# Memory norm beside the qkv projection, memory keys and values computed inside the delta rule

**Trace summary.** How to read it: one execution, slowest core, us unless ns; L and a number is a source line. 1 busy time by engine, 2 the same in 40 slices (tenths; PEclk the granted TensorE clock), 3 DMA queues, 4 the chain that set the end, 5 groups by cost and what they waited for, 6 DMA issues and landing times.

```text
span 1583.1 us, 26897 instructions; the slowest of 8 cores (1564.1 to 1583.1 us)
## 1 busy us (share of the span) xinstructions
PE 1290.1 (81%) x9736; PEld 723.8 (46%) x9736; DVE 678.3 (43%) x1735; ACT 539.4 (34%) x1133; POOL 143.3 (9%) x146
## 2 busy tenths in 40 slices
PE   2789369998577776897768465994999999999997
PEld 1333134554466664463444254442555544555543
DVE  2344534431377776364322499562222222222255
ACT  3444432434466664233212366332111100111122
POOL 4000021000433330000000000000000000010000
PEclk9999669999655555898889776997999999999999
DMA  9954142000511010842772886764443400443022
GB/s 240 154 130 95 31 69 27 2 1 5 88 22 22 22 16 8 218 144 52 153 166 69 176 236 188 228 199 67 64 64 41 53 1 1 64 65 39 0 107 108
DMA packets 117391, 135.97 MB, mean 86 GB/s; under 512 B 20110, under 2 KB 96094, under 8 KB 117231
## 3 DMA queue, kind: packets, MB, share of 16 engines
q1 hardware_dynamic: 62351, 100.17, 22.8%
q0 software_dynamic: 54912, 34.10, 16.5%
HBM read 150.91 MB, written 18.58 MB: 107 GB/s over the span
## 4 chain that ended last, share of the span: by engine, by line
PE 69%; DMA 10%; DVE 10%; issue 5%; ACT 4%; SPq 1%; POOL 0%; DVEq 0%; ACTq 0%; POOLq 0%
PE ps L385 36%; PE ps L2340 10%; PE ps L386 5%; PE ps L1041 3%; DVE Kt_at L2124 2%; DMA u_d<-upad_bu 2%; PE ps L1297 2%; DMA xin_b<-x_p 2%; PE ps L769 1%; DMA SA_ds<-sdel 1%; PE ps L446 1%; DVE msm_at L1989 1%; DMA qb_qb<-q_d 1%; DMA SB_ds<-sdel 1%; PE ps L2190 1%
## 5 line engine op out<-in xcount | busy, mean ns | idle before, releaser
L385 PE MATMUL ps<-hT_m,wsl_m 128*128 128x512 bf16 (+1 forms) x840 | 176.0, 349 | 3.5 <-ACT zT_m L1246 3.5
L2331 DVE TENSOR_TENSOR aT_f<-ps,sgf_f 128x416 bf16<-128x416 f32 (+1 forms) x110 | 64.7, 588 | 258.3 <-PE ps L386 258.3
L2322 ACT ACTIVATE sgf_f<-ps 128x416 f32<-128x416 f32 (+1 forms) x110 | 56.6, 515 | 330.0 <-PE ps L386 330.0
L2340 PE MATMUL ps<-wdn_f,aT_f 128*128 128x512 bf16 (+1 forms) x748 | 162.1, 379 | 3.4 <-DVE aT_f L2331 2.1
L385 PE MATMUL ps<-hT_m,wg_f 128*128 128x416 bf16 (+1 forms) x770 | 153.5, 340 | 12.1 <-DMA wu_f<-w_up 12.1
L385 PE MATMUL ps<-hT_m,wu_f 128*128 128x416 bf16 (+1 forms) x770 | 153.2, 339 | 0.0
L2340 PEld LDWEIGHTS ps<-wdn_f,aT_f 128*128 128x128 bf16 (+1 forms) x748 | 71.7, 97 | 93.6 <-issue 8.8
L385 PEld LDWEIGHTS ps<-hT_m,wg_f 128*128 128x128 bf16 x770 | 75.5, 98 | 72.0 <-issue 13.6
L385 PEld LDWEIGHTS ps<-hT_m,wsl_m 128*128 128x128 bf16 x840 | 71.6, 100 | 78.2 <-issue 15.2
L385 PEld LDWEIGHTS ps<-hT_m,wu_f 128*128 128x128 bf16 x770 | 75.7, 98 | 59.9 <-issue 1.4
L2349 DVE TENSOR_TENSOR x_x<-ps,x_x 128x512 f32<-128x512 f32 (+1 forms) x68 | 46.7, 688 | 73.1 <-PE ps L2340 73.1
(11 more groups left out here) (371 smaller groups left out, 2391.1 us busy)
## 6 DMA issues: line engine op xcount, KB each, us to landing
Kt_at<-cmk SPq DMA_DIRECT2D x32, 512.0 KB, 5.5
Vt_as<-cmv SPq DMA_DIRECT2D x32, 512.0 KB, 5.5
Z_bu<-u_d SPq DMA_DIRECT2D x64, 135.0 KB, 3.4
xin_b<-x_p SPq DMA_DIRECT2D x16, 512.0 KB, 11.6
xr_xr<-x_p SPq DMA_DIRECT2D x16, 512.0 KB, 4.3
y_p<-x_x SPq DMA_DIRECT2D x16, 512.0 KB, 2.6
wdn_f<-w_down POOLq DMA_DIRECT2D x4, 1408.0 KB, 16.2
wg_f<-w_gate POOLq DMA_DIRECT2D x10, 512.0 KB, 8.0
```

Source lines behind the costliest of these rows:

```text
L385: pe.e.matmul(out, lhsT=lhs(kc), rhs=rhs(kc), start=(kc == 0), stop=False)
L2322: act.e.activation(out=sgf[q % 3][:, 0:n], in_=ps[2 * (q % 3)][:, 0:n], func=AF.Silu).then_inc(*up("act_f", "sg", q))
L2331: dve.e.tensor_tensor(out=aT[:, f, t0:t0 + n], in0=ps[2 * (q % 3) + 1][:, 0:n], in1=sgf[q % 3][:, 0:n], op=ALU.mult).then_inc(*up("dve_f", ...
L2340: ins = pe.e.matmul(ps[6 + half][:n, :], lhsT=aT[:, k, t * 128:t * 128 + n], rhs=wdn[half][:, k, :], start=(k == 0), stop=(k == 10))
```

**Old kernel.**

- time, median of 3 runs: 1582.24 us (1578.06 to 1584.27)
- profiled execution: 1585.05 us, span of its slowest core 1583.1 us
- cores: 1564.1 to 1583.1 us, mean granted TensorE clock 0.857 to 0.864
- TensorE busy: 1290.1 us (81%)
- VectorE, ScalarE, GpSimd busy: 678.3, 539.4, 143.3 us
- chain that ended last: PE 69%, DMA 10%, DVE 10%, issue 5%, ACT 4%

**Reference program.**

```python
def parallel_mixer(h, ...):
    p = h @ w_in
    ...                                   # conv group, short conv, q/k/v, gated delta rule, z gate
    o, s_new = gated_delta_chunked(q, k, v, g, beta, s0)
    ...
    y = jnp.concatenate([c, d], axis=-1) @ w_out
    return y, new_conv_buf, new_sc_buf, s_new

def memory_kv(mem, norm_mem_kv, w_mk, w_mv):
    m = rms_norm(mem, norm_mem_kv)                        # (256, 1024) per core
    k = (m @ w_mk).reshape(bsz, n_mem, MEM_HEADS, MEM_HD) # returned, and attended to
    v = (m @ w_mv).reshape(bsz, n_mem, MEM_HEADS, MEM_HD)
    return k, v

def memory_attend(h, mem_k, mem_v, w_mq, w_mo):
    q = (h @ w_mq).reshape(...)
    s = einsum('blhd,bmhd->bhlm', q, mem_k) * (MEM_HD ** -0.5)
    o = einsum('bhlm,bmhd->blhd', softmax(s), mem_v)
    return o.reshape(...) @ w_mo

def decoder_layer(x, ...):
    x = x + parallel_mixer(rms_norm(x, norm_mix), ...)
    x = x + memory_attend(rms_norm(x, norm_mem_q), mem_k, mem_v, w_mq, w_mo)
    x = x + swiglu(rms_norm(x, norm_ffn), w_gate, w_up, w_down)
```

**Patch.** The memory norm (squares, means, scaling, 16 transposes, two evictions) moves into the qkv projection's steps 3 to 13. The 16 groups of memory keys and values move into the delta rule: one after step 1 of tiles 1 to 12 and one after step 3 of tiles 2, 5, 8 and 11, through the one PSUM bank that also takes the first product of each tile. Each result is evicted by ScalarE one step later and stored; the transposed keys go to a new DRAM tensor. The stage that held them loads the keys back from there and the values back from the output, cast to bf16, and then has 40 groups of the query projection with a state update after every second one. The output weights are loaded near the end of the delta rule instead of at its start, since they share buffers with the memory weights, which are loaded there now.

```diff
     otp = B.t([16, 1536], F32, "otp")
+    mem_in = B.t([128, 1024], F32, "memin")
+    mT = Alloc(nc, off_gam, off_junk, "mt").t([128, 8, 256], BF16, "mT")
...
     of = B.t([128, 512], F32, "of")
+    kmb = [B.t([128, 256], BF16, "kmb%d" % i) for i in range(2)]
+    mob = [Alloc(nc, off_nxn + i * 2048, off_hT, "mo%d" % i).t([128, 512], F32, "mob") for i in range(2)]
+    wk = [Alloc(nc, off_hT + 4 * TT * 2 + i * 8192, off_cT, "wk%d" % i).t([128, 8, 512], BF16, "wk") for i in
+          range(2)]
     Be = Alloc(nc, off_junk, off_nxn, "e")
...
-    min_ = [B.t([128, 1024], F32, "min%d" % i) for i in range(2)]
     B = Alloc(nc, off_zs, off_zs + 16384, "ds2")
...
                 pe_q2(pe, step - 2)
+            if step in (7, 12):
+                norm_transpose(pe, JKV + step // 12, 128)
         pe.wait_ge(*on("dve_q", "pre", 59))
...
                 act_q2(act, step - 2)
+            if step in (3, 8):
+                mem_ready(act, step // 8)
+                norm_square(act, JKV + step // 8, mem_in[:, :], 128)
+            if step in (4, 9):
+                norm_root(act, JKV + step // 9, 128)
+            if step == 13:
+                act.wait_ge(*on("dve_n", "xn", JKV + 1))
+                norm_evict_act(act, JKV + 1, 128, 128, mT)
         for b in range(3):
...
                 dve_q1(dve, step - 1)
+            if step in (3, 8):
+                norm_mean(dve, JKV + step // 8, 128)
+            if step in (5, 10):
+                mem_ready(dve, step // 10)
+                norm_scale(dve, JKV + step // 10, mem_in[:, :], 128)
+            if step == 11:
+                dve.wait_ge(*on("dve_n", "xn", JKV + 1))
+                norm_evict_dve(dve, JKV, 128, 0, mT)
...
     def sp_qkv(sp):
+        sp.e.dma_start(out=gam[:], in_=pr_d[:, PR_GKV:PR_GKV + 1024]).then_inc(*up16("gam", 1))
+        sp.e.dma_start(out=mem_in[:], in_=mem[0:128, :]).then_inc(*up16("mem", 0))
         sp.e.dma_start(out=ss_in[:, :], in_=ssc[:, :]).then_inc(*up16("ssin"))
         sp.e.dma_start(out=nsc_s[:, 0:2, :],
                        in_=ssc.rearrange("(s j) c -> s j c", j=3)[:, 1:3, :]).then_inc(*up16("out"))
+        sp.wait_ge(*on("dve_n", "xn", JKV))
+        sp.e.dma_start(out=mem_in[:], in_=mem[128:256, :]).then_inc(*up16("mem", 1))
         sp.wait_ge(*on("act_q", "otp", 2))
...
             pe.wait_ge(*on("dve_d", "YT", t - 1))
+        done = [u for u, (a, x) in enumerate(KSLOT) if a < t]
+        if done:
+            pe.wait_ge(*on("act_kv", "ev", done[-1]))
         for h in range(4):
...
     DK = range(-5, 5 * (NT + 2))
+    KVL = [(w_mk, mk_p, 0), (w_mk, mk_p, 1), (w_mv, mv_p, 0), (w_mv, mv_p, 1)]
+    KU = []
+    for li in range(4):
+        KU.extend([("m", li * 2), ("m", li * 2 + 1)])
+        if li < 2:
+            KU.extend([("k", li * 4 + i) for i in range(4)])
+    KSLOT = sorted([(a, 1) for a in range(1, 13)] + [(a, 3) for a in (2, 5, 8, 11)])
+
+    def kv_at(a, x):
+        return KSLOT.index((a, x)) if (a, x) in KSLOT else None
+
+    def kv_li(u):
+        kind, i = KU[u]
+        return i // 2 if kind == "m" else i // 4
+
+    def pe_kv(pe, u):
+        kind, i = KU[u]
+        li = kv_li(u)
+        if u == 0:
+            normed(pe, JKV + 1)
+        if u >= 1:
+            pe.wait_ge(*on("act_kv", "ev", u - 1))
+        pe.wait_ge(*on("wk%d" % (li % 2), li))
+        if kind == "m":
+            mt = i % 2
+            mm8(pe, ps[0][:, :], lambda kc: mT[:, kc, mt * 128:(mt + 1) * 128],
+                lambda kc: wk[li % 2][:, kc, :]).then_inc(*up("pe_kv", "u", u))
+        else:
+            c4 = i % 4
+            mm8(pe, ps[0][:, 0:256], lambda kc: wk[li % 2][:, kc, c4 * 128:(c4 + 1) * 128],
+                lambda kc: mT[:, kc, :]).then_inc(*up("pe_kv", "u", u))
+        C.up("pe_kv", 0, ("w", li))
+
+    def act_kv(act, u):
+        kind, i = KU[u]
+        act.wait_ge(*on("pe_kv", "u", u))
+        if kind == "m":
+            if i >= 2:
+                act.wait_ge(*on("st_mo%d" % (i % 2), i - 2))
+            act.e.activation(out=mob[i % 2][:], in_=ps[0][:, :], func=AF.Copy).then_inc(*up("act_kv", "ev", u))
+        else:
+            if i >= 2:
+                act.wait_ge(*on("st_km%d" % (i % 2), i - 2))
+            act.e.activation(out=kmb[i % 2][:], in_=ps[0][:, 0:256], func=AF.Copy).then_inc(*up("act_kv", "ev", u))
+
+    def sp_kv(sp, u):
+        kind, i = KU[u]
+        sp.wait_ge(*on("act_kv", "ev", u))
+        if kind == "m":
+            wd, od, half = KVL[i // 2]
+            mt = i % 2
+            sp.e.dma_start(out=od[mt * 128:(mt + 1) * 128, half * 512:(half + 1) * 512],
+                           in_=mob[i % 2][:]).then_inc(*up16("st_mo%d" % (i % 2), i))
+        else:
+            sp.e.dma_start(out=km_d[i], in_=kmb[i % 2][:]).then_inc(*up16("st_km%d" % (i % 2), i))
 
     def ok(t):
         return 0 <= t < NT
...
+                pe_kv(pe, kv_at(a, x))
 
     def act_delta(act):
         for k in DK:
...
             if ok(a - 2) and x >= 2:
                 act_chain(act, a - 2, x)
+            if kv_at(a, x - 1) is not None:
+                act_kv(act, kv_at(a, x - 1))
             if ok(a + 1):
                 act_decay(act, a + 1, x)
 
...
             if ok(a + 1):
                 pool_decay(pool, a + 1, x)
+            if (a, x) in ((7, 0), (10, 0)):
+                li = a // 3
+                pool.wait_ge(*on("pe_kv", "w", li - 2))
+                load3(pool, wk[li % 2][:, :, :], w_mv, (li - 2) * 512, 512, "wk%d" % (li % 2), li)
+            if (a, x) in ((13, 0), (14, 0)):
+                pool.wait_ge(*on("pe_kv", "w", a - 11))
+                load3(pool, wo[a - 13][:, :, :], w_out, (a - 13) * 512, 512, "wo%d" % (a - 13))
 
     def sp_delta(sp):
         sp.wait_ge(*on("gdd"))
         sp.wait_ge(*on("edd"))
         for u in range(NT + 2):
+            for i, (a, x) in enumerate(KSLOT):
+                if x == 3 and u == a + 4:
+                    sp_kv(sp, i)
             if u < NT:
                 if u >= 2:
                     sp.wait_ge(*on("act_d", "eGb", u - 2))
                     sp.wait_ge(*on("pool_d", "D", u - 2))
                 sp.e.dma_start(out=Gb[u % 2][:], in_=g_d[u:u + 1, :].to_broadcast([128, 512])).then_inc(
                     *up16("Gb%d" % (u % 2), u))
+            for i, (a, x) in enumerate(KSLOT):
+                if x == 1 and u == a + 3:
...
         pe_ds0(pe)
-        pe.wait_ge(*on("wo", 1))
+        pe.wait_ge(*on("wo0"))
...
     def ds_of(u):
-        return u // 3 if u % 3 == 2 and u // 3 < NS else None
+        return u // 2 if u % 2 == 1 and u // 2 < NS else None
 
...
-        sp.e.dma_start(out=gam[:], in_=pr_d[:, PR_GKV:PR_GKV + 1024]).then_inc(*up16("gam", 1))
-        for mt in range(2):
-            sp.e.dma_start(out=min_[mt][:], in_=mem[mt * 128:(mt + 1) * 128, :]).then_inc(*up16("mem%d" % mt))
         for s in range(2):
             sp_sload(sp, s)
-        for u, (kind, k) in enumerate(UB):
-            if kind == "m":
-                wd, od, half = KVL[k // 2]
...
+        sp.e.dma_start(out=kmT[:], in_=km_d.rearrange("c p m -> p c m")).then_inc(*up16("kmd"))
+        for u in range(40):
             s = ds_of(u)
             if s is not None:
                 sp.wait_ge(*on("dve_ds", "Sn", s))
...
     def pool_b(pool):
-        for li, (wd, od, half) in enumerate(KVL):
-            if li >= 2:
-                pool.wait_ge(*on("pe_kv", "w", li - 2))
-            load3(pool, wk[li % 2][:, :, :], wd, half * 512, 512, "wk%d" % (li % 2), li)
-            if li == 1:
-                pool.wait_ge(*on("dve_n", "xn", JKV + 1))
-                load3(pool, wq[1][:, :, :], w_mq, 512, 512, "wq1", 0)
-
-    def mem_ready(e, i):
-        e.wait_ge(*on("mem%d" % i))
-        if e.name == "dve":
-            e.wait_ge(*on("gam", 1))
+        load3(pool, wq[1][:, :, :], w_mq, 512, 512, "wq1", 0)
...
-                    lambda kc: h2T[:, kc, t0:t0 + n]).then_inc(*up("pe_mq", "qa", k))
-            elif kind == "m":
-                li, mt = k // 2, k % 2
-                if k == 0:
-                    normed(pe, JKV + 1)
-                pe.wait_ge(*on("wk%d" % (li % 2), li))
-                if k >= 2:
-                    pe.wait_ge(*on("act_kv", "mo", k - 2))
-                else:
-                    pe.wait_ge(*on("act_ds", "vt"))
-                if k >= 6:
-                    pe.wait_ge(*on("dve_kv", "v", k - 2))
-                mm8(pe, ps[4 + mt][:, :], lambda kc: mT[:, kc, mt * 128:(mt + 1) * 128],
-                    lambda kc: wk[li % 2][:, kc, :]).then_inc(*up("pe_kv", "mo", k))
-                C.up("pe_kv", 0, ("w", li))
...
-            if u in (8, 9):
-                norm_transpose(pe, JKV + u - 8, 128)
+        for u in range(40):
+            c, bi = qcb(u)
+            t0, n = BLK[bi]
+            if u % 20 == 0:
+                pe.wait_ge(*on("wq%d" % (u // 20), 0))
+            if u >= 2:
+                pe.wait_ge(*on("act_mq", "qa", u - 2))
```

(107 more changed lines are left out.)

**After the run.** Run time went down by 1.1%.

The changed kernel takes 1564.07 us (median of 4 runs, 1559.19 to 1567.1) against 1580.2 us before (median of 4 runs, one more than in the table of the kernel before): ratio 0.9886, 95% interval 0.9854 to 0.9917. Forecast were 1565 us, within 1546 to 1583 us. The profiled execution took 1559.19 us, its slowest core spans 1557.6 us.

The account below looks back on a forecast made before the run. TensorE was taken to bound the memory stage, with load waits, and the delta rule at half clock, with short dependences between TensorE, ScalarE and VectorE. Sum: 1582 - 44 (memory stage) + 23 (delta rule) + 4 (norm) = 1565 us, range 1546 to 1583.

Parts of the forecast that it names:

- The memory stage gives back 44 us: Memory stage: taking out the sixteen memory products, and the shorter wait at the first state update, save about 44 us together.
- the stretch of the products: Memory stage, 790 to 836 us: 46 us less 7 for about six state updates leaves 39 us, some 13 idle.
- the first state's late load: Memory stage: TensorE's 8.5 us wait at the first state update shrinks by 5 us, without 2 MB of weights loading beside.
- The expected squeeze of the state updates: Memory stage: two updates stand closer together; their loads should keep up, but in the worst case waits give 5 us back.
- Sixteen products at half clock are 41 us on TensorE's path, of which 8 us hide in idle time: Delta rule: eight wide and eight narrow products take 27 + 14 us; each hides about half a microsecond of idle time.
- The clock rises around some products, worth about 10 us: Delta rule: the dense products raise TensorE's clock around some of them, taking about 10 us off the added time.
- What moved along costs nothing on the path: Delta rule and after: the round trip through DRAM and the moved output weights add nothing to the path.
- The norm adds 4 us, by transposes and small delays: Qkv projection: the memory norm moved there adds 4 us of transposes and small delays.
- The forecast's worst case: Whole kernel: half clock, nothing hidden, 8 us for evictions, 5 us given back; 44 us saved, 58 paid, 1596 us.

**Why the prediction was right.**

The time, 1564 us against 1565 us forecast, and the balance behind it held. The main cause of the gain: the memory stage lost 45.5 us (129.7 to 84.2 us on the median core), and the same sixteen products cost only 21.5 us in the delta rule (228.7 to 250.2 us), because they raised TensorE's clock there. With as much TensorE time in 64x64 matmuls in their place the clock stayed at 0.51 instead of 0.64 on the slowest core, the stage took 264.9 us, and the gain could not be told from zero (ratio 0.9975, 0.9948 to 1.0002). That the forecast came within 1 us is in part luck: the clock gave 4.7 us more than was forecast, the work that moved along cost 3.5 us more, and the stages' differences add up to -22.3 us on the median core, where the forecast's terms add up to -17 and 16.1 were measured on the slowest. Point by point:

- **The memory stage gives back 44 us, 39 of them the stretch of the products, 5 the first state's late load.** It gave 45.5 us. With the weight loads alone left out of the kernel before, the stage took 115.7 us: 14.0 us were waits that the loads caused and the clock that fell in them (8.9 us idle, 4.7 us busy time of TensorE), 31.5 us the products, their norm and evictions. The expected squeeze of the state updates stayed small: one wait of 3.8 us on the slowest core.
- **Sixteen products at half clock are 41 us on TensorE's path, of which 8 us hide in idle time.** Held at half clock: with small matmuls of 43.9 us in their place, 40.7 us more than the stubs of a kernel with almost no product, the stage was 32.7 us longer than that kernel's (232.2 us). In the changed kernel itself nothing was hidden: TensorE's idle time in the stage rose, from 64.5 us before to 73.8 us.
- **The clock rises around some products, worth about 10 us.** The mechanism was right, the size too small: 14.7 us (264.9 - 250.2). It is 25 us of TensorE's busy time (200.6 to 175.4), of which 10 us came back as idle time (63.7 to 73.8). Before, the stage ran at 0.51, after at 0.64, with 0.85 in one tile that holds products and 0.50 in the tiles after the last of them. The Trainium skill, "TensorE: Matmul & The Clock Gate", section "What's actually happening", says that the throttled state is the default and that activity releases it. The run with the products agrees; in the run with small matmuls TensorE was busy for more of the stage (202.8 of 266.5 us against 177.6 of 252 us), and the clock stayed low all the same.
- **What moved along costs nothing on the path.** The forecast said so of the moved output weights and of the way through DRAM, and had no term for the evictions, stores and memory weight loads that came with the products. This step failed, by little: with the products all but left out, the stage with its evictions, stores and weight loads took 232.2 us, 3.5 us more than before. In that run VectorE's scaling of a tile's values lasted 2.23 us instead of 1.95, and the tiles followed each other at 13.3 us instead of 13.0. The keys' and values' way through DRAM did cost nothing: the attention to FFN stages took 209.8 us after, 209.7 before.
- **The norm adds 4 us, by transposes and small delays.** 4.8 us were measured, 5.7 us with the issue of its own two loads, but the step had the wrong cause. The 16 transposes are two groups of 0.61 us; a wait of 2.3 to 4.5 us is new, for a load that now stands behind the norm's two loads in the queue. No run moved these loads.
- **Not foreseen: VectorE.** Four bf16 scalings took 1.95 us in most tiles before, 2.2 to 3.3 us in most after, and 0.74 us where GpSimd was idle. Moved two steps earlier, they shortened the delta rule by 15.8 us in the changed kernel (250.2 to 234.4) and by 7.8 us in the one before (228.7 to 220.9). They stood on the path before as well, and more so after: about 8 us of the 21.5 us go with them, and no term of the sum named them. The 3.5 us above are probably among these 8. With the products left out or replaced by small matmuls, at the low clock, the scaling took 2.2 to 2.5 us in most tiles, and 2.7 to 3.1 us in most with the products and the higher clock. The Trainium skill, "SBUF — State Buffer", section "Who interferes with whom", says that `tensor_scalar` can enter a mode with two ports that VectorE shares with GpSimd, and that whoever starts second then blocks until the first is done. The trace fits: a single scaling takes 0.24 us, at worst 1.31 us, and the operation of GpSimd beside it 1.16 us. No run took GpSimd's work away, so how much of the 8 us is this slowing and how much the scaling's place in VectorE's order stays open.

The forecast's worst case was 1596 us: half clock, nothing hidden, 8 us for the extra evictions, 5 us of new waits of the state updates. It was priced too high: at half clock 8 us still hid, what moved along cost 3.5 us, and the kernel only came back to about its old time.

Still open: why the clock is higher, 0.69 on the slowest core, when each product is cut in halves a step apart. That kernel's delta rule took 241.7 us, 8.5 us less than with whole products. TensorE's wait for ScalarE's squares fell from 19.4 to 9.7 us there, but its idle time in all did not fall (73.8 to 76.4 us); its busy time did (175.4 to 164.0 us), so the 8.5 us are the clock's.

**What to carry to other kernels.**

Work moved into a stage that runs at the half clock is not to be priced by that clock alone: the same sixteen products cost 18 us where they raised it and 33 us in a form of the same length that did not. Compare TensorE's busy and idle time of a stage apart, not one of its waits: with the products in halves one wait fell by 9.7 us and the idle time did not. Before adding to a busy loop, look for instructions of VectorE that last longer beside GpSimd than alone, and stand where TensorE waits; moving four of them two steps earlier gave 15.8 us. A new load put ahead of an old one on the same queue delays the old one's reader, here by up to 4.5 us.

**What the runs showed of the hardware that was not expected.**

- 64 matmuls of 64x64 back to back (3.60 us) left the clock at 0.50, and the stage at 0.51 to 0.53, where eight matmuls of 128x512 or 128x256 in the same places lifted the stage to 0.62 to 0.68; eight in two groups of four lifted it to 0.69 to 0.75.
- The same four VectorE scalings of 128x128 bf16 took 0.74, 1.96 or 2.86 us, with none, two or three operations of GpSimd beside them.
